# A new front for a two-layer backbone: weight units of the modulation behind the chunk products

## The chip, the cores and the metric
One core of one Trainium2 chip runs the kernel. The metric is the device time in microseconds (us) of one execution.

## What is computed
A diffusion backbone of two layers over 256 latent and 256 context tokens of width 1024, in float32. Cut to what matters:

```python
for i in range(DEPTH):                       # 2
    sh_m, sc_m, g_m, sh_f, sc_f, g_f = split(silu(c) @ ada_w[i] + ada_b[i])      # and the same for c_ctx
    u_lat = rms_norm(h_lat, norm_mix[i]) * (1 + sc_m) + sh_m                     # u_ctx in the same way
    if i == 0:   # S5: per direction, 64 groups of 16 channels, 64 complex states
        lam_bar = exp(lam * step); b_bar = (lam_bar - 1) / lam * b
        h = linear_recurrence(b_bar @ u, lam_bar)   # latent starts from the final context state
        y = real(c_mat @ h) summed over directions + d * u_lat
        z = gelu(y); y_lat = z * sigmoid(z @ glu_w + glu_b)
    else:        # centred pooling, windows 2, 4, 8, 16
        y_lat = pool_mixer(u_lat)
    h_lat = h_lat + g_m * y_lat
    ffn = swiglu if i == 0 else moe_swiglu   # dense 2816; 8 experts of 3584, top 2
    h_lat = h_lat + g_f * ffn(rms_norm(h_lat, norm_ffn[i]) * (1 + sc_f) + sh_f)
return rms_norm(h_lat, norm_final)
```

## The kernel before, in words
The program is written by hand: each engine has its own stream of instructions in a fixed order, and semaphores join them. The front is everything up to the GLU of layer 0. After it come the dense SwiGLU (weights through a ring of six slots of 1 MB, each split by ScalarE, `high`, and VectorE, `low`, into two parts), the pooling layer, and the experts.

*Modulation weights.* The product of the two conditions with `ada_w` is cut into 48 units of 1 MB (`ada(first, last)`; eight units make a block of 2048 columns). SyncE loads them in order into a ring of NADA = 3 slots, each load after the unit three before it has been used. TensorE takes the units between other steps, in the order written at the end of its setup. VectorE adds the bias (`mod_add`), and ScalarE's queue writes the sums to DRAM (`mod_out`), from where rows are read back spread over the partitions.

*The S5 mixer.* Each stream is cut into 32 chunks of eight tokens, and the 64 groups into eight batches b of eight groups. VectorE makes the powers of lam_bar by a series and squarings, then the discretised B (L1160 to L1191). `p_table(b)` makes the products of B and the powers (six operations, L1200 to L1205); TensorE transposes them (`p_transpose`, L786) into `E_sb`, and ScalarE empties the banks (`p_evac`, L471). u is normalised and modulated by VectorE in token order (L1237, L1238), transposed, written to DRAM and read back by chunk positions (`u_evac`, L490). `e_matmul(b)` (L810) makes the chunk sums: these are the chunk products. `e_evac(b)` puts them in `e_sb` (L503, L506). `scan(h)` runs over 62 chunk steps for one half of the groups (L1278 to L1284). `g_table` makes C times the powers, on GpSimd for six batches and on VectorE for two. `kernels(b)` (L833) makes the impulse responses inside a chunk; they go to DRAM (L512) and come back as Toeplitz blocks (`toeplitz_in`, L522), which `inside(b)` (L843) multiplies with u. `from_states(h)` (L855) adds what the starting state of each chunk gives. Gelu (L541) and a DRAM round trip of z follow, then transposes (L912), the GLU product (L924) and its elementwise work.

*Two halves.* The G tables, `e_sb`, `M_sb` and the banks have room for half of the groups, so the steps from p_table to gelu run for groups 0 to 31 and then for 32 to 63. The order on TensorE is written out by hand, the units among the steps:

```python
            ada(8, 10)
            e_matmul(0)
            p_transpose(2)
            ada(10, 13)
            e_matmul(1)
            p_transpose(3)
            ada(13, 16)
            e_matmul(2)
            e_matmul(3)
            ada(16, 24)
```

Of the kernel before, what the change touches and what calls it, by code (L numbers as in the profile page):

```python
# [18 lines left out]

# [4 lines left out]
P = 128  # L24
D = 1024
# [19 lines left out]
NADA = 3  # L45
# [5 lines left out]
def build(nc, x_in, ctx_in, cond_in, ada_w, ada_b, norm_mix, norm_ffn, norm_final,  # L51
          lam_re, lam_im, log_step, b_re, b_im, c_re, c_im, d_skip, glu_w, glu_b,
          pool_w, pool_b, pool_scale, w_gate, w_up, w_down, router, e_gate, e_up, e_down,
          consts, pool_mat, out):
# [4 lines left out]
    mod_d = nc.dram_tensor("mod_scratch", (2, 2, NMOD * D), F32).ap()  # L59
# [6 lines left out]
    with ctx:  # L66
# [8 lines left out]
        def at(o, *dims, of=None):  # L75
            n = 1
            for d in dims:
                n *= d
            v = (of or mem)[:, o:o + n]
# [15 lines left out]
        era = [s5_mem]  # L95
# [9 lines left out]
        G_re = take(HG, CH, GW)  # L105
        G_nim = take(HG, CH, GW)
        E_off = o[0]
        E_sb = take(2, BG, 2, P)
        b_raw = at(E_off, 2, GROUPS, GW, of=s5_mem)
        e_off = o[0]  # L110
        e_sb = take(2 * NCH, 2, HG)
        bc = at(e_off, 4, D, of=s5_mem)
        U_off = o[0]
        U_sb = take(GROUPS, 2 * NCH)
        tmp = at(U_off, 32, GROUPS, of=s5_mem)
        M_off = o[0]
        M_sb = take(2, BG, P)
        S_rhs = take(2, HG, NCH)
        ut = at(M_off, 2, TT, D, of=s5_mem)
        P_re = take(BG, CH, GW)  # L120
        P_im = take(BG, CH, GW)
        C_sb = take(2, GROUPS, GW)
        Bp_sb = take(2, GROUPS, GW)
        Bb_sb = take(2, GROUPS + 1, GW)
        pw = take(4, GROUPS, CH)
        T_sb = take(4, 2, 240)
        T_mid = take(4, 2, GW)
        DU_off = o[0]

        y_in = take(BG, CH, GW)  # L130
        y_sb = take(CH, BG * GW)
        stage = at(DU_off, 4, 512, of=s5_mem)
        N_off = o[0]
        tmpP = take(BG, CH, GW)
        tmpG = take(BG, CH, GW)
        Npow = at(N_off, CH + 1, 2, GROUPS, of=s5_mem)
        LT = take(2, 2, GROUPS)
        sc4 = take(2, 2, HG)
        sc2 = take(2, HG)
        D_sb = take(GROUPS // 4)  # L140
        DD = take(GROUPS // 4, GW)
        adab = take(2, 512)
        mod_sb = take(512)
        cs = take(2, KT, 2)
        assert o[0] <= TOTAL - NADA * 2048, o[0]
        ring_a = at(TOTAL - NADA * 2048, NADA, 2048, of=s5_mem)

# [45 lines left out]
        ADA_UNITS = 2 * 3 * KT  # L193

# [38 lines left out]
        def _(sp):  # L233
            sp.dma_start(at(0, 4, P), consts).then_inc(S("consts_in"), 16)
            sp.dma_start(cs[:, 0], cond_in).then_inc(S("cond_in"), 16)
            for j, src in enumerate((lam_re, lam_im, log_step)):
                sp.dma_start(tmp[:, j], src).then_inc(S("lam_in"), 16)
            for j, src in enumerate((b_re, b_im)):
                sp.dma_start(b_raw[:, j], src).then_inc(S("b_in"), 16)
            for j, src in enumerate((c_re, c_im)):  # L240
                sp.dma_start(C_sb[:, j], src).then_inc(S("c_in"), 16)
            sp.dma_start(D_sb, d_skip).then_inc(S("d_in"), 16)
            sp.dma_start(hlat, x_in.rearrange("(t p) n -> p t n", p=P)).then_inc(S("x_in"), 16)
            sp.dma_start(ut[:, 1], ctx_in.rearrange("(t p) n -> p t n", p=P)).then_inc(S("x_in"), 16)

            for n in range(ADA_UNITS):
                l, r, k = n // (3 * KT), n // KT % 3, n % KT
                if n >= NADA:
                    sp.wait_ge(S("ada_used"), n - NADA + 1)
# [1341 lines left out]
```

## Time and profile before

| | |
|---|---|
| median of 3 runs | 1745.69 us (1739.82 to 1749.05) |
| the profiled execution | 1746.83 us |
| its span, first to last instruction | 1745.3 us |
| mean granted TensorE clock | 0.883 of full |
| TensorE matmul busy | 1392.6 us, 80% |
| VectorE busy | 1274.4 us, 73% |
| ScalarE busy | 885.0 us, 51% |
| GpSimd busy | 140.3 us, 8% |
| moved by DMA | 494.70 MB |

Busy times are of the profiled execution. Matmuls are pipelined, so that a busy TensorE is not one at its peak. In rows, PE is TensorE, DVE is VectorE, ACT is ScalarE, POOL is GpSimd and SP is SyncE; a q behind the name means its queue of issued transfers. A float32 product shows as two matmul records.

### The profile page before, as it was taken

The numbers are of one execution on the slowest core, as the hardware profiler recorded it, in microseconds if no ns is written. First come the engines' busy times: TensorE is split into PE (matmuls) and PEld (weight loads), VectorE is DVE, ScalarE is ACT, GpSimd is POOL, SyncE is SP. The second block draws the span as 40 slices with busy tenths as digits, with TensorE's granted clock in tenths as the row PEclk, the third lists the DMA queues.
The fourth block names the chain that finished last, engine by engine and source line by source line (L and its number), as shares of the span: only waits on it lengthen the run. The fifth ranks groups of instructions, "written<-read, shape, count | busy, mean of one in ns | idle before, by whom it ended". The sixth has DMA issues, their size and how long they took to land.

```text
span 1745.3 us, 19100 instructions
## 1 busy us (share of the span) xinstructions
PE 1392.6 (80%) x7554; PEld 1122.9 (64%) x7554; DVE 1274.4 (73%) x1608; ACT 885.0 (51%) x704; POOL 140.3 (8%) x86
## 2 busy tenths in 40 slices
PE   3026656536499995569999999999999999999991
PEld 0014234413299994458888888888888888888881
DVE  8983657691545443639888888988988888888884
ACT  1012314211243331336777777776777767777771
POOL 2910227100000000010000000000000000000001
PEclk9557767666799997679999999999999999999996
DMA  9019874377865451239999999999999999999982
GB/s 351 19 61 168 293 181 182 120 174 250 352 261 196 170 213 74 108 147 385 380 381 385 366 401 379 361 407 373 376 391 370 394 374 366 407 374 365 382 316 86
DMA packets 96496, 494.70 MB, mean 283 GB/s; under 512 B 18864, under 2 KB 31152, under 8 KB 42896
## 3 DMA queue, kind: packets, MB, share of 16 engines
q1 hardware_dynamic: 65312, 448.18, 66.3%
q10 hardware_dynamic: 25568, 24.25, 6.6%
q0 software_dynamic: 5520, 20.97, 3.1%
q8 instruction: 62, 1.02, 0.2%
q14 instruction: 34, 0.28, 0.0%
HBM read 473.42 MB, written 19.96 MB: 283 GB/s over the span
## 4 chain that ended last, share of the span: by engine, by line
PE 74%; DVE 13%; DMA 6%; ACT 3%; ACTq 3%; issue 1%; POOL 0%; DVEq 0%; POOLq 0%; SPq 0%
PE bank L1031 12%; PE bank L1035 12%; PE bank L1032 12%; PE bank L1058 6%; PE bank L1059 6%; PE bank L1063 6%; PE bank L940 3%; PE bank L941 2%; PE bank L945 2%; DMA s_mem<-kernel_scratch 2%; PE bank L924 2%; PE bank L1043 1%; ACTq L490 1%; PE bank L843 1%; PE bank L967 1%; PE bank L968 1%
## 5 line engine op out<-in xcount | busy, mean ns | idle before, releaser
L1365 DVE TENSOR_TENSOR w_lo<-weight_ring,w_hi 128x2048 fp32r<-128x2048 f32 x369 | 824.1, 2286 | 76.7 <-ACT w_hi L591 76.1
L591 ACT ACTIVATE w_hi<-weight_ring 128x2048 fp32r<-128x2048 f32 x369 | 685.6, 1915 | 56.8 <-PE bank L1063 54.3
L1031 PE MATMUL bank<-w_hi,x_hi 128*128 128x512 f32 x896 | 355.9, 397 | 1.4 <-DVE x_lo L1484 1.4
L1032 PE MATMUL bank<-w_hi,x_lo 128*128 128x512 f32 x896 | 350.2, 391 | 0.0
L1035 PE MATMUL bank<-w_lo,x_hi 128*128 128x512 f32 x896 | 240.7, 391 | 1.2 <-DVE w_lo L1365 1.2
L1035 PEld LDWEIGHTS bank<-w_lo,x_hi 128*128 128x128 f32 x896 | 168.7, 188 | 36.9 <-DVE w_lo L1365 1.7
L1031 PEld LDWEIGHTS bank<-w_hi,x_hi 128*128 128x128 f32 x896 | 169.1, 189 | 36.0 <-DVE x_lo L1484 1.8
L1032 PEld LDWEIGHTS bank<-w_hi,x_lo 128*128 128x128 f32 x896 | 169.2, 189 | 33.4
L1058 PE MATMUL bank<-w_hi,h_hi 128*128 128x512 f32 x448 | 175.2, 391 | 1.4 <-DVE h_lo L1479 1.4
L1059 PE MATMUL bank<-w_hi,h_lo 128*128 128x512 f32 x448 | 174.4, 389 | 0.0
L701 ACT ACTIVATE late_mem<-bank 128x512 f32<-128x512 f32 x56 | 33.5, 598 | 189.5 <-PE bank L1035 189.5
L1063 PE MATMUL bank<-w_lo,h_hi 128*128 128x512 f32 x448 | 119.8, 389 | 0.0
L771 PE MATMUL bank<-s_mem 128*2 128x512 f32 x384 | 65.9, 805 | 57.9 <-DMA s_mem<-ada_w 57.1
L786 PE MATMUL bank<-common_mem,s_mem 128*128 128x128 f32 x128 | 26.5, 378 | 104.6 <-DVE s_mem L1205 86.7
L1058 PEld LDWEIGHTS bank<-w_hi,h_hi 128*128 128x128 f32 x448 | 84.1, 188 | 18.9 <-DVE h_lo L1479 1.6
L1063 PEld LDWEIGHTS bank<-w_lo,h_hi 128*128 128x128 f32 x448 | 84.1, 188 | 17.6
L1059 PEld LDWEIGHTS bank<-w_hi,h_lo 128*128 128x128 f32 x448 | 84.1, 188 | 17.2
L786 PEld LDWEIGHTS bank<-common_mem,s_mem 128*128 128x128 f32 x128 | 21.0, 195 | 112.1 <-DVE s_mem L1205 90.7
L940 PE MATMUL bank<-x_hi,w_hi 128*128 128x256 f32 x352 | 87.9, 289 | 1.4 <-DVE x_lo L1375 1.4
L941 PE MATMUL bank<-x_lo,w_hi 128*128 128x256 f32 x352 | 87.7, 288 | 0.0
L381 POOL DMA_DIRECT2D expert_rows<-late_mem x8 | 4.3, 538 | 948.6 <-ACT late_mem L716 948.6
L1479 DVE TENSOR_TENSOR h_lo<-bank,h_hi 128x512 fp32r<-128x512 f32 x56 | 38.7, 691 | 55.9 <-ACT h_hi L709 55.9
(249 smaller groups left out, 1524.0 us busy)
## 6 DMA issues: line engine op xcount, KB each, us to landing
weight_ring<-e_gate SPq DMA_DIRECT2D x112, 1024.0 KB, 7.3
weight_ring<-e_up SPq DMA_DIRECT2D x112, 1024.0 KB, 8.0
weight_ring<-e_down SPq DMA_DIRECT2D x112, 1024.0 KB, 7.1
s_mem<-ada_w SPq DMA_DIRECT2D x48, 1024.0 KB, 7.4
weight_ring<-w_gate SPq DMA_DIRECT2D x11, 1024.0 KB, 4.9
weight_ring<-w_up SPq DMA_DIRECT2D x11, 1024.0 KB, 5.8
weight_ring<-w_down SPq DMA_DIRECT2D x11, 1024.0 KB, 4.9
expert_rows<-late_mem POOLq DMA_DIRECT2D x1, 8192.0 KB, 24.3
```

Source lines behind the costliest of these rows:

```text
L591: nc.scalar.activation(w_hi[:, u % NPIECE], ring[:, u % NSLOT], ACT.Copy).then_inc(S("high"), 1)
L771: ins = mm(bank[n % 2][32 * q:32 * q + 2, :], cs[:, 1, k], ring_a[:, u % NADA, q * 512:(q + 1) * 512], start=k == 0, stop=k == KT - 1, til ...
L786: ins = tr(psum(2 + n % 2, 4, P)[:, i], t[:, g].rearrange("p k h -> p (k h)"), ident)
L940: mm(dst[f], wh[:, k, F[f]], x_hi[:, k], start=f == 0 and k == 0, stop=False)
L941: mm(dst[f], wh[:, k, F[f]], x_lo[:, k], start=False, stop=False)
L1031: mm(dst, x_hi[:, 4 * half + k, 0:P], wh[:, k], start=half == 0 and k == 0, stop=False)
L1032: mm(dst, x_lo[:, 4 * half + k, 0:P], wh[:, k], start=False, stop=False)
L1035: ins = mm(dst, x_hi[:, 4 * half + k, 0:P], wl[:, k], start=False, stop=half == 1 and k == 3)
L1058: mm(bank[4 + h][:, :], h_hi[:, 2 * half + f], wh[:, f, cols], start=c == 0 and half == 0 and f == 0, stop=False)
L1059: mm(bank[4 + h][:, :], h_lo[:, 2 * half + f], wh[:, f, cols], start=False, stop=False)
L1063: ins = mm(bank[4 + h][:, :], h_hi[:, 2 * half + f], wl[:, f, h * 512:h * 512 + 512], start=False, stop=c == NF1 - 1 and half == 1 and f == 1)
L1365: tt(w_lo[:, u % NPIECE], ring[:, u % NSLOT], w_hi[:, u % NPIECE].bitcast(F32), SUB).then_inc(S("low"), 1)
```

## The change
Only the front and the memory it uses are rewritten; from the transposes ahead of the dense SwiGLU on, the engines do the same work. In words:

- All 64 groups are handled in one pass. `s5_mem` is laid out anew, with tables that lie over others whose use is past (G over E; C over `hlat`, so that x is read a second time).
- u: x and ctx are transposed by a product with a diagonal of the inverse norms (`x_transpose`), and ScalarE modulates them in channel order (`modulate`), with scale and shift taken from the first block by transposes instead of a DRAM round trip.
- The factor of the discretised B is moved into the tables of C (`V_tab`). Complex products are made with three real ones. E tables: five operations a batch on VectorE. G tables: three, all on VectorE; the chunk kernels and the state products then take three and four products where they took two.
- GpSimd makes only the sums of the kernels and the D term, and its queue carries the kernels to DRAM, the bias rows and the modulation rows.
- The scan is a tree over the 32 context chunks and then 31 single steps.
- SyncE's queue carries the u and U copies. Eight units are loaded into four slots at the start; the later 40 use two slots. No unit stands between the chunk products; later ones stand between pairs of `kernels`, between the `inside` steps, ahead of and behind `from_states`, and between the GLU's four quarters.

TensorE's order and that of SyncE, ScalarE, GpSimd and VectorE, cut:

```diff
-NADA = 3
+NADA = 4
+NRING = 2
...
+        def ada_slot(u):
+
+            if u < KT:
+                return u % NADA, u // NADA + 1
+            return 2 + u % 2, (u - KT) // 2 + 3
...
+            ada_load(0, KT)
+            sp.wait_ge(S("xn_pe"), KT)
             for j, src in enumerate((c_re, c_im)):
                 sp.dma_start(C_sb[:, j], src).then_inc(S("c_in"), 16)
...
+            for k in range(KT):
+                sp.wait_ge(S("u_mod"), 2 * (k + 1))
+                sp.dma_start(u_d[k * 8:(k + 1) * 8].rearrange("g h b a -> (g h) (b a)"), xnT[:, k]).then_inc(S(f"u_out{k // 4}"), 16)
...
+            ada_load(KT, 31)
...
+            sp.wait_ge(S("m_done"), 8)
+            sp.dma_start(glu_sb[:, 0:KT - 1], glu_v[:, 0:KT - 1]).then_inc(S("glu_in"), 16)
+            sp.wait_ge(S("mod_out"), 128)
+            sp.dma_start(glu_sb[:, KT - 1:KT], glu_v[:, KT - 1:KT]).then_inc(S("glu_in"), 16)
+            sp.dma_start(hlat, x_in.rearrange("(t p) n -> p t n", p=P)).then_inc(S("x_again"), 16)
+            ada_load(31, ADA_UNITS)
...
+            bias_in(1)
...
+            pool.wait_ge(S("G_ready"), 8)
...
+                kernels_sum(b)
+            kernels_to_dram(0)
...
+            kernels_to_dram(1)
+            mod_out(1)
+            bias_in(2)
+            mod_out(2)
+            for n in range(3, 6):
+                bias_in(n)
+                mod_out(n)
...
+            xn_evac()
+            act.wait_ge(S("pow_ready"), 1)
+            powers_out(pwE, Npow[:, 1:CH + 1, 0], "W_out")
...
+            mod_evac(0)
+            modulate()
+            for b in range(6):
+                E_evac(b)
             e_evac(0)
...
+            E_evac(6)
             e_evac(1)
...
+            E_evac(7)
+            act.wait_ge(S("V_ready"), 1)
+            powers_out(pwG, V_tab[:, :, 0], "V_out")
+            for b in range(2, 8):
+                e_evac(b)
+            for b in range(4):
+                kernels_evac(b)
+            kernels_evac(4)
+            kernels_evac(5)
             toeplitz_in(0)
+            kernels_evac(6)
+            kernels_evac(7)
+            mod_evac(1)
+            start_states(1, 0, 1)
+            toeplitz_in(1)
             toeplitz_in(2)
...
+            start_states(2, 1, 16)
+            toeplitz_in(3)
+            mod_evac(2)
+            start_states(3, 16, 28)
+            start_states(4, 28, NCH)
             y_gelu(0)
...
+            mod_evac(3)
...
+            mod_evac(4)
...
+            mod_evac(5)
...
+            ada(0, 4)
+            x_transpose()
+            ada(4, 8)
+            mod_transpose()
+            for b in range(6):
+                E_transpose(b)
+            e_matmul(0)
+            E_transpose(6)
+            e_matmul(1)
+            E_transpose(7)
+            for b in range(2, 8):
+                e_matmul(b)
+            u = 8
+            for b in range(0, 8, 2):
                 kernels(b)
...
+                kernels(b + 1)
+                ada(u, u + 2)
+                u += 2
+            ada(u, u + 3)
+            u += 3
+            for b in range(8):
+                inside(b)
+                if b < 7:
+                    ada(u, u + 1)
+                    u += 1
+            ada(u, 31)
             from_states(0)
...
             from_states(1)
+            ada(31, 35)
...
                 ins.then_inc(S("glu_pe"), 1)
+                ada(35 + 3 * j, 38 + 3 * j)
+            ada(47, ADA_UNITS)
 
             pe.wait_ge(S("u1_ready"), 2)
+            pe.wait_ge(S("mod_row"), 6)
...
+            for b in range(8):
+                tt(K1, over(B_dif, b), by(pwE, 0, b), MUL)
...
+                link(tt(E_re, over(B_nim, b), by(pwE, 1, b), MUL))
+                tt(E_re, E_re, K1, ADD).then_inc(S("E_re"), 1)
...
+                link(tt(E_im, over(B_re, b), by(pwE, 2, b), MUL))
+                tt(E_im, E_im, K1, SUB).then_inc(S("E_im"), 1)
...
+            for b in range(8):
+                lead = (0, 0, 2, 4, 8, 10, 14, 16)[b]
+                if lead:
+                    dve.wait_ge(S("e_bank"), lead)
+                G = G_tab(b)
+                for j, src in enumerate((C_sum, C_sb[:, 0], C_sb[:, 1])):
+                    ins = tt(G[:, j], over(src, b), by(pwG, j, b), MUL)
+                ins.then_inc(S("G_ready"), 1)
...
+            for step in (1, 2, 4, 8, 16):
+                pairs = NCH // (2 * step)
...
+            for a in range(1, NCH):
+                i = NCH - 1 + a
+                prev = h0 if a == 1 else e_sb[:, i - 1]
+                link(tt(sc, prev.unsqueeze(2).to_broadcast([P, 2, 2, GROUPS]), LT, MUL))
+                link(tt(sc[:, 0], sc[:, 0], e_sb[:, i], ADD))
+                ins = tt(e_sb[:, i], sc[:, 0], sc[:, 1], ADD)
```

## Rows read from the trace of the kernel before

**Rows 1.** Windows: us, busy of PE, PEld, DVE, ACT, POOL, clock, DMA, GB/s.

```profile
0.00:45.00 45.00, 13.10 (x64) 0.88 (x64) 37.15 (x103) 8.59 (x13) 14.21 (x11) 0.95 0.92 351
45.00:98.00 53.00, 0.00 (x0) 0.00 (x0) 52.24 (x26) 0.20 (x1) 45.98 (x18) 0.50 0.02 6
...
660.00:1745.30 1085.30, 993.16 (x4478) 822.30 (x4476) 875.28 (x550) 714.29 (x510) 16.33 (x24) 0.95 0.86 336
```

**Rows 2.** The chain that ended last, two longest pieces of the front: start, us, what.

```profile
210.83 18.28 DMA s_mem<-kernel_scratch
...
353.44 9.72 DMA kernel_scratch<-s_mem
```

**Rows 3.** Timeline of VectorE: start us, us, engine, line, operation, operands.

```profile
5.84 0.23 DVE L1115 SCALAR_TENSOR_TENSOR s_mem<-s_mem 128x64 f32<-128x64 f32 x1
...
13.21 0.42 DVE L1128 TENSOR_TENSOR s_mem<-s_mem 128x256 f32<-128x256 f32 x1
13.67 0.29 DVE L1129 TENSOR_TENSOR s_mem<-s_mem 128x128 f32<-128x128 f32 x1
...
27.28 0.23 DVE L1153 COPY s_mem<-s_mem 128x128 f32<-128x128 f32 x1
...
54.43 3.36 DVE L1187 TENSOR_TENSOR s_mem<-s_mem 128x1024 f32<-128x1024 f32 x1
...
89.94 2.99 DVE L1200 TENSOR_TENSOR s_mem<-s_mem 128x1024 f32<-128x1024 f32 x1
...
110.76 1.22 DVE L1201 TENSOR_TENSOR s_mem<-s_mem 128x1024 f32<-128x1024 f32 x1
```

**Rows 4.** Timeline of TensorE's matmuls.

```profile
19.08 1.89 PE L771 MATMUL bank<-s_mem 128*2 128x512 f32 x8 [19.08 <-DMA s_mem<-ada_w]
...
152.28 7.09 PE L810 MATMUL bank<-s_mem 128*128 128x64 f32 x32 [4.77 <-DMA s_mem<-u_scratch]
...
184.66 3.79 PE L810 MATMUL bank<-s_mem 128*128 128x64 f32 x32
...
229.16 6.18 PE L843 MATMUL bank<-s_mem 128*32 128x128 f32 x32 [10.62 <-DMA s_mem<-kernel_scratch]
...
267.56 6.21 PE L855 MATMUL bank<-s_mem 128*32 128x128 f32 x128 [5.37 <-ACT s_mem L537]
...
375.14 4.57 PE L843 MATMUL bank<-s_mem 128*32 128x128 f32 x29 [21.56 <-DMA s_mem<-kernel_scratch]
```

**Rows 5.** Timeline of ScalarE and of its queue.

```profile
186.70 1.05 ACT L503 ACTIVATE s_mem<-bank 64x512 f32<-64x512 f32 x1 [5.71 <-PE bank L810]
187.77 1.05 ACT L506 ACTIVATE s_mem<-bank 64x256 f32<-64x256 f32 x2
...
363.19 21.06 ACTq L522 DMA_DIRECT2D s_mem<-kernel_scratch  x16
...
407.89 1.06 ACT L541 ACTIVATE s_mem<-s_mem 128x1024 f32<-128x1024 f32 x1 [13.28 <-DVE s_mem L1294]
```

**Rows 6.** Windows while U, then Toeplitz blocks, are read; columns as in rows 1.

```profile
158.00:162.00 4.00, 3.31 (x15) 2.75 (x14) 0.00 (x0) 0.00 (x0) 0.00 (x0) 0.50 1.39 95
...
364.00:368.00 4.00, 0.00 (x0) 0.00 (x0) 4.00 (x35) 0.00 (x0) 0.00 (x0) 0.50 1.15 128
```

**Rows 7.** One line's transfers: the 48 loads of modulation weights, L250.

```profile
DMA to landing us min/median/max: 4.7/7.4/16.2
```

**Rows 8.** Timeline from the GLU product to the first SwiGLU product.

```profile
418.07 3.77 PE L912 MATMUL bank<-common_mem,late_mem 128*128 128x128 f32 x16 [11.53 <-DMA late_mem<-z_scratch]
422.53 29.61 PE L924 MATMUL bank<-glu_sb,late_mem 128*128 128x512 f32 x64 [0.69 <-ACT late_mem L611]
...
453.44 3.69 ACT L591 ACTIVATE w_hi<-weight_ring 128x2048 fp32r<-128x2048 f32 x2
...
461.73 1.06 ACT L423 ACTIVATE late_mem<-common_mem 128x1024 f32<-128x1024 f32 x1 [3.38 <-DVEq L1349]
...
478.43 0.58 PE L940 MATMUL bank<-x_hi,w_hi 128*128 128x256 f32 x1 [1.41 <-DVE x_lo L1375]
```

More of the change, by code:

```diff
@@ L135, in build, with G_tab @@
[L135 to L146, printed above, removed]
+        FORM = BG * CH * GW
+        def G_tab(b):
+            return at(3 * FORM * b, 3, BG, CH, GW, of=s5_mem)
@@ new lines, in ada_load @@
+            def ada_load(first, last):
+                for u in range(first, last):
+                    l, r, k = u // (3 * KT), u // KT % 3, u % KT
+                    slot, loads = ada_slot(u)
+                    if u >= NADA:
+                        sp.wait_ge(S("ada_used"), u - (NADA if u < KT else NRING) + 1)
+                    sp.dma_start(ring_a[slot], ada_w[l, k * P:(k + 1) * P, r * 2048:(r + 1) * 2048]).then_inc(ada_full[slot], 16)
+            ada_load(0, KT)
+            sp.wait_ge(S("xn_pe"), KT)
@@ new lines, in kernels_to_dram @@
+            def kernels_to_dram(h):
+                pool.wait_ge(S("T_ready"), 4 * (h + 1))
+                for q in range(4):
+                    pool.dma_start(t_d[h * HG + q:(h + 1) * HG:4].rearrange("m h n -> h m n"),
+                                   T_sb[32 * q:32 * q + GW].rearrange("p b j n -> p (b j) n")).then_inc(S("t_out"), 16)
+            bias_in(1)
+            pool.wait_ge(S("d_in"), 16)
+            pool.wait_ge(S("ident_in"), 16)
+            pool.wait_ge(S("G_ready"), 8)
@@ new lines, in _ @@
+            squares(hlat, junk[:, 0:2], small[:, 0:2], "sq0")
+            squares(ctx_rows, junk[:, 2:4], small[:, 2:4], "sq0")
+            act.wait_ge(S("sq0"), 4)
+            act.wait_ge(S("clear"), 2)
+            nc.scalar.activation(small[:, 4:8], small[:, 0:4], ACT.Sqrt, bias=small[:, 8:9], scale=1.0 / D).then_inc(S("rt0"), 1)
+            act.wait_ge(S("inv0"), 1)
+            act.wait_ge(S("ident_in"), 16)
+            for j in range(4):
+                nc.scalar.activation(diag[:, j], ident, ACT.Copy, scale=small[:, 4 + j:5 + j]).then_inc(S("diag"), 1)
@@ new lines, in kernels_evac, with start_states @@
+                copy(T_b[:, :, 0:P], back, "T_copied")
+                copy(T_b[:, :, P:240], ahead[:, :, GW:P], "T_copied")
+                copy(T_mid[:, b], ahead[:, :, 0:GW], "T_copied")
+            def start_states(k, a0, a1):
+                act.wait_ge(S("states"), k)
+                for r, sign in ((0, 1.0), (1, -1.0)):
+                    if a0 == 0:
+                        pairs = ((S_rhs[0:64, r, :, 0], h0[0:64, r]), (S_rhs[64:P, r, :, NCH - 1], h0[64:P, r]))
+                    else:
+                        src = e_sb[:, NCH - 1 + a0:NCH - 1 + a1, r].rearrange("p i g -> p g i")
+                        pairs = ((S_rhs[0:64, r, :, a0:a1], src[0:64]), (S_rhs[64:P, r, :, NCH - a1:NCH - a0], src[64:P][:, :, ::-1]))
+                    for dst, v in pairs:
+                        nc.scalar.activation(dst, v, ACT.Copy, scale=sign).then_inc(S("S_out"), 1)
@@ L908, in transpose_rows @@
+            def transpose_rows(src, done, read, base, first=0):
                 for j in range(4):
@@ new lines, in _ @@
+            tt(V_tab, V_tab, V_part, ADD).then_inc(S("V_ready"), 1)
+            dve.wait_ge(S("V_ready"), 1)
+            for (rows, re), (_, im) in zip(halves(V_tab[:, :, 0]), halves(V_tab[:, :, 1])):
+                by_k = [pwG[rows, j].rearrange("p g k -> p k g") for j in range(3)]
+                tt(by_k[1], im, re, SUB)
+                link(stt(by_k[2], re, -1.0, im, MUL, SUB))
+            dve.wait_ge(S("c_in"), 32)
+            link(tt(C_sum, C_sb[:, 0], C_sb[:, 1], ADD))
+            dve.wait_ge(S("V_out"), 2)
```

828 lines of the change are left out of this document (345 added, 483 removed).

## Prediction

> **What bounds the kernel now.** I read three views in this order. First the windows: the front (layer 0's state-space mixer up to its GLU) takes the first 478 us and from there the clock, TensorE and the transfers are close to full; the diff leaves that tail as it is, so only the start of the first SwiGLU product at 478.43 has to move [rows 1, 8]. Second the chain that ended last: inside the front it runs through VectorE tables, then through waits for the DRAM round trips of the Toeplitz kernels, 9.7 us to write and 18.3 us to read [rows 2]. Third the engines in order of time. From 45 to 98 us VectorE is busy 52 of 53 us and GpSimd 46, and TensorE does nothing: while both work on the same kind of operands, a 128x1024 product takes VectorE 3.36 us, alone it takes 1.22 [rows 1, 3]. So the front is a string of latencies, no engine's total.
>
> **The change, part by part.** Clock times are from the span's start; "before" reached the same points as the rows say.
>
> *To the first table.* The powers chain ran 5.84 to 27.28 [rows 3]. The new one has fewer, shorter steps of the same 0.1 to 0.4 us rows (five rounds of three for six of four, and squarings on single columns): about 17 us from 4.3, done at 21.4. The first weight unit arrived at 19.08 behind 4.3 MB [rows 4]; it now stands behind 3.1 MB, 3 us less: 15.8. Four units, then 32 transposing products, at 0.12 us a record (3.79 us for 32) [rows 4], 64 records: 25 to 34. ScalarE then copies the powers (two 64x512 at 1.05) [rows 5]: 36.4, where the E tables start; the tables of before started at 89.94 [rows 3] because VectorE did the discretised B first, at the contended price. That work is gone, replaced by three real products for a complex one.
> The second four units, sum, transposes and 16 modulating copies of 256 columns at 0.33 (between 0.26, a quarter of 1.06 for 1024, and 0.53, half of 1.05 for two with long strides) [rows 5] give u at 46.6. Its 2 MB return in 256-byte runs at 95 GB/s with the transfer engines full [rows 6]; with no weight units beside them I take 105: 20 us, half at 58, all at 68. Hidden: tables take longer.
>
> *E tables.* Eight of five 1.22 us operations: 6.1 each, 49 in all [rows 3], plus 4 us where the second table waits for ScalarE busy modulating and for products placed between transposes: 36.4 + 53 = 89.3.
>
> *Chunk products, no unit between.* Per table TensorE needs 3.79 us at full clock, 7.1 at half [rows 4]; ScalarE empties two banks at 1.05 + 1.05 each, 4.3 us [rows 5]. ScalarE sets the pace, six tables from 99 to 125. Taking weight units out of this stretch is worth nothing by itself; the cover is VectorE: after 7.7 us for the G coefficients (some 20 small operations, 4, and three of 1.22), 4 for halves and C sum, 24 products at 1.17 = 28 us: 89.3 + 39.7 = 129. Without that cover a unit here would cost 1.05 us.
>
> *Kernels and their round trip.* Evacuations wait for all G tables: 129 to 134, sums 0.8, GpSimd issues the writes: 9.7 us and 1.4 for the first issue before [rows 2], I add 1.5 for a queue the trace does not show with this transfer (bounds: nothing, and another 9.7): 147.5, and 149 after two evacuations. The new scan (tree: 12 operations at 1.22, 12 shorter ones 5.8, four squarings of the factor 4.4, 25 us; then 31 steps of 0.46 + 0.32 + 0.32 by the rows of 0.42 and 0.29) [rows 3] ends at 190 and is not late: its readers come at 231.
>
> *Toeplitz products.* Before, a first call of eight reads landed 12 us after issue with no weights around it (363.19 to 375.14), and the read behind 229.16 took 18.3 us with weights beside it [rows 2, 4, 5]. A call is 1.05 MB in 512-byte runs, at 128 GB/s 8 to 9 us of all engines [rows 6]. Four calls, 0.5 MB of kernels and units 16 to 20 at 2.6 us each come due together. Units 16 to 18 stand ahead of the first product: unit 16 is loading from 153 on, 18 only once 16 is used: 168. Two products and unit 19 (3.1 and 1 to 1.9 us) end at 175, which releases call three; call two is through at 183 (149 + 34 of transfers), call three at 197, call four, issued at 190, at 210. Last two products and a unit: 217.
> The Trainium skill (DMA: Bandwidth & Descriptors, Specifications) puts the smallest transfer for line rate at 512 bytes. By it these calls would run near 351 GB/s and the stage end some 20 us sooner; the 512-byte row at 128 GB/s contradicts it, and I go by the row.
>
> *Weights behind.* 32 of the 40 units after the eighth now come behind the kernel products, with two slots for three. A load took 4.7 / 7.4 / 16.2 us (least, median, most) with up to three in flight [rows 7]. With two and nothing else moving I take 5 us, nearer the least: bounds 4.7 and 7.4. Units 26 to 30 before the state products: 2 ready, 28 and 29 at +7, 30 at +14.5: 231.5. State products are 256 records a half, for 128 in 6.2 us at half clock, 4 at full [rows 4]: 10 + 8: 249.5. Gelu to transposes took 407.89 to 418.07 [rows 5, 8], one more operation now: 11.2, plus 4.5 for the transposes: GLU at 265. Units 31 to 34 fit beneath.
> *Moved waits and transfers.* Bias rows and modulation rows (24 and 24 of a few KB) go from ScalarE's queue to GpSimd's; each is needed a block of units later, 20 us or more, so I cost them at nothing; without that lead a block would end some 3 us later. In ScalarE's order the copy of the third block's row stands ahead of the last state copies: it waits for unit 23, near 201, holds 7.6 us of copies, all done at 209 with the states needed at 231. The fifth block's copy stands ahead of the sigmoids and holds them to unit 39, near 294; the last sigmoid is the one that counts. SyncE now also carries the u and U copies, GLU weights (3.5 MB) and a second read of x (1 MB, since C lies on it); they are issued near 225 to 232, behind unit 30, and needed at 260 and later.
> GLU took 29.6 [rows 8]. Now three units follow each quarter: two are ready, the third's load starts when the first is used, 1.05 + 5 + 1.5: 7.6 us, three times ahead of the last quarter, 22.8, and 2 us each for a restart at half clock: 29.6 + 22.8 + 6 = 58.4. Last quarter ends at 323.4.
>
> *Into SwiGLU.* SyncE issues the ring's first transfers only behind unit 47, issued when 45 is used: 325.5. Five MB (46, 47, pool weights, gate, up) at 351 GB/s [rows 1] are 15 us: 340.5. ScalarE converts both pieces ahead of the squares (in order; it did so at 453.44, ring long full) [rows 8]: 1.9, first square 1.05, second starts 343.5. From there to the first product it took 478.43 - 461.73 = 16.7 [rows 8]: 360.2. TensorE's new wait for unit 47's row (about 337, copied after the square root) is met before the transposes.
>
> Saving 478.4 - 360.2 = 118.2 us. On the profiled execution, 1746.83 with a span of 1745.3, that gives 1628.6; it lies 1.1 above the median of the runs shown, so **1628 us**.
>
> **Rivals.**
> 1. *Everything lands early.* Loads at 4.7, GpSimd's queue costing nothing, Toeplitz reads overlapped: about 2 + 1.5 + 15 + 4 (two restarts at half clock fewer), -22: 1606. For: the first 45 us ran at 351 GB/s [rows 1]; against: the front was never without waits.
> 2. *Two slots stream badly.* Each of some 13 exposed loads costs 7.4 instead of 5 (+31) and GpSimd's writes the other bound (+8): 1667. For: the median; against: it was measured with three in flight.
> 3. *Half clock through the front.* From 45 to 98 the granted clock was 0.50 [rows 1]. If the gaps hold TensorE at 1.2 GHz, the GLU alone grows by 29.6 minus the 6 I counted, chunk products by 6 x 2.8, mostly exposed at VectorE's end only by 8: 1628 + 24 + 8 = 1660. Against: long products brought the clock up inside one block (7.1 then 3.8 us). The Trainium skill (TensorE: Matmul & The Clock Gate, HAM oscillation) says that repeated waits for transfers make each block start throttled; that is this rival's mechanism, and weight waits inside the GLU are its place.
> 4. *Slower than before: the weight stream becomes the path.* With two slots, a unit costs (landing + 1.9) / 2. From 129 to the SwiGLU there are 38 loads and some 25 us behind the last; to pass 478 each must take 8.5 us, a landing above 15.1. At the row's most, 16.2 us, the units end at 129 + 38 x 9.05 = 473 and the kernel at 1765. Against: that was the most of 48 loads, the median half of it. At 0.03 it is the case in which the sign turns.
> 5. *The change doesn't shift the front*: tables late because ScalarE's order (modulate ahead of E copies, coefficients ahead of chunk copies) serialises them. Each such point is 8 to 15 us; all three give 1655.
>
> **How the numbers follow.** Forecast within 15 us: 0.48; rival 1 0.15; rival 2 0.17; rival 3 0.10; rival 5 0.07; rival 4 0.03. The range leaves out rival 4 and the far ends of 1 and 2: 1600 to 1668. A measurement of this kernel tells about 0.5%, 9 us, from no change. Every case but rival 4 is far past it; of their 0.97 I give 0.01 each to "slower" and "same" for what I overlooked: faster 0.95, same 0.01, slower 0.04.
>
> **What would show it.** After: first E table near 36 us, eighth near 89, 1.22 us operations and an idle GpSimd; chunk products paced by ScalarE's 4.3 us; all G tables near 129; last Toeplitz product near 217; state products waiting for a weight unit, not for the scan; GLU quarters 14 to 16 us apart; ScalarE waiting for the ring's first piece near 340; first SwiGLU product near 360 and from there the same 1267 us as before. The forecast is wrong if the tables start late, if reads beside weights take over 20 us a call, or if the tail changes length.

## The result, and the profile after

The new kernel takes 1663.7 us (median of 4 runs, 1655.65 to 1667.19), the kernel before 1743.36 beside it: a ratio of 0.9534, 95% interval 0.9486 to 0.9581. It is 80 us faster. The forecast said 118 (1628 us, range 1600 to 1668): sign and range held, and the point lies 36 us too low. The profiled execution took 1655.65 us with a span of 1654.0.

First the windows of the new kernel, one for each stage; the columns are those of [rows 1].

```profile
0.00:45.00 45.00, 20.47 (x148) 9.97 (x148) 31.43 (x90) 25.21 (x48) 0.20 (x4) 0.99 0.76 300
45.00:98.00 53.00, 34.80 (x180) 30.33 (x181) 42.84 (x51) 29.22 (x50) 0.00 (x0) 0.62 0.84 106
98.00:143.00 45.00, 45.00 (x341) 44.88 (x341) 35.01 (x31) 28.55 (x40) 2.25 (x4) 0.51 0.01 1
143.00:164.00 21.00, 15.90 (x504) 8.71 (x481) 20.38 (x25) 3.29 (x14) 14.09 (x16) 0.84 0.70 234
164.00:232.00 68.00, 38.72 (x439) 19.83 (x440) 36.50 (x110) 21.21 (x30) 10.47 (x24) 0.75 1.08 271
...
294.00:349.00 55.00, 43.70 (x144) 14.96 (x144) 3.30 (x4) 3.75 (x6) 4.00 (x8) 0.88 0.51 186
...
386.30:1654.00 1267.70, 1174.52 (x5762) 994.78 (x5762) 958.77 (x603) 782.45 (x562) 16.38 (x24) 0.96 0.83 321
```

The last row answers to the tail of [rows 1, 8]: 1267.7 us for 1266.9. All of the gain is in the front: its last row starts at 386.30 where it started at 478.43. Look at 98 to 143: TensorE is busy all 45 us, at a granted clock of 0.51, while the transfers move 1 GB/s. Then 164 to 232 has the transfer engines full.

VectorE in order of time, the first table, the wait in the second, the two waits in the last G tables, and the scan:

```profile
35.53 1.23 DVE L1249 TENSOR_TENSOR s_mem<-s_mem 128x1024 f32<-128x1024 f32 x1 [9.00 <-ACT s_mem L465]
...
51.25 1.22 DVE L1258 TENSOR_TENSOR s_mem<-s_mem 128x1024 f32<-128x1024 f32 x1 [6.05 <-PE bank L878]
...
92.08 1.23 DVE L1259 TENSOR_TENSOR s_mem<-s_mem 128x1024 f32<-128x1024 f32 x1
...
132.72 1.22 DVE L1298 TENSOR_TENSOR s_mem<-s_mem 128x1024 f32<-128x1024 f32 x1 [6.49 <-PE bank L890]
...
139.54 1.23 DVE L1298 TENSOR_TENSOR s_mem<-s_mem 128x1024 f32<-128x1024 f32 x1 [3.33 <-PE bank L890]
...
147.45 1.53 DVE L1308 TENSOR_TENSOR s_mem<-s_mem 128x1024 f32<-128x1024 f32 x1
```

TensorE from the second chunk products to the first SwiGLU product; the 7.09 and 3.79 us, the Toeplitz, state and GLU products of [rows 4, 8] have their successors here:

```profile
90.55 3.68 PE L890 MATMUL bank<-s_mem 128*128 128x64 f32 x32
...
192.81 2.42 PE L922 MATMUL bank<-common_mem,s_mem 128*32 128x128 f32 x15
...
215.40 3.41 PE L922 MATMUL bank<-common_mem,s_mem 128*32 128x128 f32 x15 [4.53 <-DMA common_mem<-kernel_scratch]
...
247.77 7.18 PE L933 MATMUL bank<-s_mem 128*32 128x128 f32 x240
...
274.39 1.88 PE L846 MATMUL bank<-s_mem,common_mem 2*2 2x512 f32 x8 [6.55 <-DMA s_mem<-ada_b]
...
288.12 1.89 PE L836 MATMUL bank<-s_mem,common_mem 128*2 128x512 f32 x8 [8.45 <-DMA s_mem<-ada_w]
...
294.14 7.13 PE L987 MATMUL bank<-glu_sb,late_mem 128*128 128x512 f32 x16 [0.69 <-ACT late_mem L669]
...
307.05 1.89 PE L836 MATMUL bank<-s_mem,common_mem 128*2 128x512 f32 x8 [3.95 <-DMA s_mem<-ada_w]
...
340.06 9.21 PE L987 MATMUL bank<-glu_sb,late_mem 128*128 128x512 f32 x16
...
386.30 0.58 PE L1006 MATMUL bank<-x_hi,w_hi 128*128 128x256 f32 x1 [1.41 <-DVE x_lo L1393]
```

And the chain that ended last, between 90 and 200 us: start, us, what.

```profile
98.65 40.87 PE bank L890 x192
...
149.54 1.12 POOL s_mem L379
...
157.68 5.84 DMA kernel_scratch<-s_mem
...
168.39 10.47 DMA s_mem<-ada_w
...
180.95 10.16 DMA s_mem<-ada_w
```

GpSimd in between, the products for the skip matrix and one of the small sums:

```profile
143.22 6.24 POOL L396 TENSOR_TENSOR s_mem<-common_mem 32x256 f32<-32x256 f32 x4 [42.02 <-DVE s_mem L1298]
...
151.81 1.30 POOL L379 TENSOR_TENSOR s_mem<-s_mem 128x32 f32<-128x32 f32 x1
```

The chain of [rows 2] ran through Toeplitz reads and writes. This one runs 41 us through the chunk products, then through weight units that land 10 us after the previous one left their slot, while the Toeplitz blocks are read. Behind them the same kind of wait returns with every unit without cover: TensorE waits 77.2 us in all for weights, 25 times. Of these 18.4 us are the first four units, before anything else could start; behind the chunk products it is 58.8 us in 21 waits. How far each point is behind the forecast says where the missing 36 us went:

| point | forecast | profile | behind |
|---|---|---|---|
| last E table | 89.3 | 93.3 | 4.0 |
| all G tables | 129 | 143.1 | 14.1 |
| kernel writes issued | 134.8 | 156.0 | 21.2 |
| writes landed | 147.5 | 163.5 | 16.0 |
| first Toeplitz product | 168 | 192.8 | 24.8 |
| state products start | 231.5 | 247.8 | 16.3 |
| GLU starts | 265 | 294.1 | 29.1 |
| last GLU quarter ends | 323.4 | 349.3 | 25.9 |
| first SwiGLU product | 360.2 | 386.3 | 26.1 |

26.1 and 0.8 in the tail make 1655 of the forecast's 1628.6. The other 8 us to the median are what one execution differs from the next, and the granted clock goes with it: the four took 1655.65, 1660.85, 1666.56 and 1667.19 us at mean clocks of 0.905, 0.904, 0.898 and 0.900. In this profile the second chunk products stood at full clock (3.68 us); in the profiles of four late slots and of the early ring below, the same up to there, they took 6.93 and the last six began at 104.8 instead of 98.5.

### The profile page after: what moved, and what is told of

Read it like the earlier page. It is cut to its first block, busy times and chain, and to the rows that moved or that the text cites. A ratio compares the mean times of both kernels' runs of the same rounds, so it can differ in the third digit from the quotient of the medians.

```text
span 1654.0 us, 19636 instructions
## 1 busy us (share of the span) xinstructions
PE 1419.4 (86%) x8150; PEld 1145.7 (69%) x8150; DVE 1149.6 (70%) x935; ACT 910.5 (55%) x770; POOL 57.5 (3%) x98
## 4 chain that ended last, share of the span: by engine, by line
PE 80%; DMA 8%; DVE 6%; ACT 2%; issue 1%; POOL 1%; SPq 1%; ACTq 0%; DVEq 0%; POOLq 0%
PE bank L1098 12%; PE bank L1102 12%; PE bank L1099 12%; PE bank L1125 6%; PE bank L1126 6%; PE bank L1130 6%; DMA s_mem<-ada_w 5%; PE bank L890 3%; PE bank L1006 3%; PE bank L1007 3%; PE bank L1011 3%; PE bank L987 2%; PE bank L836 2%; PE bank L1110 1%; PE bank L1033 1%; PE bank L1034 1%
## 5 line engine op out<-in xcount | busy, mean ns | idle before, releaser
L465 ACT ACTIVATE s_mem<-bank 128x512 f32<-128x512 f32 (+5 forms) x119 | 66.0, 604 | 123.5 <-PE bank L846 43.7
L836 PE MATMUL bank<-s_mem,common_mem 128*2 128x512 f32 x384 | 66.2, 777 | 77.2 <-DMA s_mem<-ada_w 77.2
L836 PEld LDWEIGHTS bank<-s_mem,common_mem 128*2 128x2 f32 x384 | 7.1, 84 | 117.6 <-DMA s_mem<-ada_w 80.3
L1006 PEld LDWEIGHTS bank<-x_hi,w_hi 128*128 128x128 f32 x352 | 69.4, 197 | 2.2 <-DVE x_lo L1393 1.8
```

What stands on the lines that cost most here:

```text
L465: nc.scalar.activation(dst, src, ACT.Copy).then_inc(S(name), n)
L836: ins = mm(bank[n % 2][32 * q:32 * q + 2, :], cs[:, 1, k], ring_a[slot][:, q * 512:(q + 1) * 512], start=k == 0, stop=False, tile_position ...
L1006: mm(dst[f], wh[:, k, F[f]], x_hi[:, k], start=f == 0 and k == 0, stop=False)
```

## Experiments

Each ran with the kernel before on the same chip. The medians of before lay between 1743.1 and 1744.8 in all groups, so the medians can be set beside the new kernel's 1663.7.

### What holds the clock down in the chunk products

**Single units between the products.**

```
 for b in range(2, 8):
     e_matmul(b)
+    if b < 7:
+        ada(u, u + 1)      # u from 8; five fewer later
+        u += 1
```

> The new kernel with one weight unit behind each of the chunk products of batches 2 to 6, five units fewer later (the last pair of kernels is followed by two, the three extra ones are gone). Theory 1 (the clock): in the new kernel's trace 192 records of chunk products took 41.0 us at a granted clock of 0.50 because nothing but them ran; with units between, the clock is full and the stretch from 98.5 takes 26 to 32 us, G tables done near 133 instead of 143, and with three weight waits of 10 us ahead of the Toeplitz products gone the kernel is 10 to 20 us faster than the new one (1645 to 1653). Rival (the products themselves are slow in this layout): they stay at 0.21 us a record, the units add 5 to 9 us there, G tables later, and the total is within 5 us of the new kernel's 1663.7.

```profile
109.83 7.09 PE L890 MATMUL bank<-s_mem 128*128 128x64 f32 x32
116.84 1.88 PE L836 MATMUL bank<-s_mem,common_mem 128*2 128x512 f32 x8
```

1667.47 us (1643.7 to 1668.02), ratio 0.9527 [0.9463, 0.959]: the same as the new kernel. Chunk products of about 7.09 us with a unit of 1.88 between each pair, granted clock 0.50 throughout; the stretch is 10 us longer (51.1 for 41.0) and the five units saved behind it pay for that. In this profile one unit between the products did not raise the clock. One of the four executions was 24 us faster than the others, at a mean clock of 0.913 for their 0.897 and 0.898. That is the time that theory 1 had given (1645 to 1653), but it was not the profiled one, so where its clock was higher is open.

**The same pause filled with products that need no load.**

```
+    if b < 7:
+        for q in range(4):
+            mm(bank[0][32 * q:32 * q + 2, :], cs[:, 1, 0], U_sb[:, 8 * q:8 * q + 8], ...)
```

> The new kernel with four products of the condition column with 512 columns of U behind each of the chunk products of batches 2 to 6, written to a bank that is overwritten later: the work of a unit without its load; the weight units stay where they are. Theory 1 (the clock): clock full for most of the stretch, 41.0 us become 28 to 34, G tables near 135, total 5 to 10 us under the new kernel. Rival (layout, not clock): 41.0 us become 46 or more, total same or up to 5 us slower.

1679.58 us, 0.9632 [0.9601, 0.9664]. Again 7.09 us each at 0.50. The 9.4 us put into the chunk stretch cost 16 in the medians: here nothing hid what was added to the stretch, and the runs don't show where the rest of the 16 arises. The run above has a stretch of the same length, so the two together price five units taken out of the later stream: 12 us.

**Kernel products between.**

```
     e_matmul(b)
+    if b == 3:
+        kernels(0)
+        kernels(1)
```

> The products of the first two Toeplitz tables (192 records each, 3.3 us at full clock, 4.6 at half) stand behind chunk products 3, all else as in the new kernel. Theory 1 (something other than more chunk products has to run on TensorE before the clock rises; in the new kernel it rose inside the first of these passes, behind 41 us of chunk products at 0.50): tables 2 and 3 take 7.1 us each at 0.50, the two passes 9, tables 4 to 7 take 3.8 each at 1.00; all G tables at 137 where the new kernel has 143, and the two passes no longer stand behind them, so the time falls by 6 to 10 us, to 1654 to 1658. Rival (the clock stays at 0.50 whatever stands there, or falls again in the next chunk products): tables 4 to 7 at 7.1 us, G tables at 150, two passes saved later: 0 to 5 us slower than the new kernel, 1664 to 1669.

1663.1 us, 0.9547 [0.9513, 0.9582]: neither gain nor loss. The timeline of TensorE shows each side half right:

```profile
102.93 13.75 PE L890 MATMUL bank<-s_mem 128*128 128x64 f32 x64
116.61 3.84 PE L907 MATMUL bank<-s_mem 64*32 64x128 f32 x191
...
121.65 3.79 PE L890 MATMUL bank<-s_mem 128*128 128x64 f32 x32
125.93 18.70 PE L890 MATMUL bank<-s_mem 128*128 128x64 f32 x96 [0.50 <-ACT s_mem L465]
```

The clock rose inside other products, held for one table (3.79 us), and fell again inside the next three (18.7 us, where full clock would give 11.4), with TensorE busy all the time but for the 0.50 us ahead of them.

**Blocks of three units' worth**, thrown away, ahead of tables 2, 4 and 6:

```
+    for q in range(12 if b in (2, 4, 6) else 0):
+        mm(bank[0][32 * (q % 4):32 * (q % 4) + 2, :], cs[:, 1, 0], U_sb[:, ...], ...)
     e_matmul(b)
```

> Adds work that is thrown away: twelve wide products (as many as three weight units issue) ahead of each of chunk products 2, 4 and 6, on data that is there. Single ones between the products left the clock at 0.50. Theory 1 (in the kernel before, blocks of three units stood ahead of its chunk products at 1.00, and the length of the block is what counted): the first block takes 5.7 us at 0.50, the tables 3.8 us at 1.00 and later blocks 2.9: 23 + 11.5 = 34.5 us where the new kernel has 41: 5 us faster, 1656 to 1661. Rival (no block does it; before, it was the pauses and transposes between): 41 + 17 us, all at 0.50, about 17 us slower, 1679 to 1683.

```profile
101.01 4.29 PE L951 MATMUL bank<-s_mem,common_mem 128*2 128x512 f32 x24
105.23 3.79 PE L890 MATMUL bank<-s_mem 128*128 128x64 f32 x32
109.56 4.10 PE L890 MATMUL bank<-s_mem 128*128 128x64 f32 x32 [0.54 <-ACT s_mem L465]
...
127.30 3.79 PE L890 MATMUL bank<-s_mem 128*128 128x64 f32 x32
131.57 4.08 PE L890 MATMUL bank<-s_mem 128*128 128x64 f32 x32 [0.49 <-ACT s_mem L465]
```

The mechanism held: all six tables at 1.00, paced by ScalarE as the prediction had it, the stretch 34.6 us with its fill, for 41. The time did not: 1664.67 us, 0.9554 [0.9514, 0.9593]. From the start of the stretch the kernel writes were issued 51.1 us later, for 57.5 in the new kernel, and the state products came after 148.0, for 149.3: of 6.4 us gained 5.1 are gone between the two, where TensorE waits for weight units and Toeplitz reads. The half clock is real, but the 6.4 us that were left of its cure after the fill's own time did not reach the end. What a full clock without the fill would give was not measured.

What decides the clock stays open. It is not the kind of product alone: in the profile of four late slots below, with the new kernel's code up to there, it rose inside the first of the six tables (granted clock 1.00 from 108 to 110 us) and was back at 0.50 in the second:

```profile
104.86 4.57 PE L909 MATMUL bank<-s_mem 128*128 128x64 f32 x32
110.19 34.36 PE L909 MATMUL bank<-s_mem 128*128 128x64 f32 x160 [0.76 <-ACT s_mem L484]
```

### The weight stream

**A quarter of each load from unit 8 on** (256 KB for 1 MB; the modulation rows are then made partly of old weights, no work on the engines changes):

```
-sp.dma_start(ring_a[slot], ada_w[l, k * P:(k + 1) * P, r * 2048:(r + 1) * 2048])...
+sp.dma_start(ring_a[slot][:, 0:2048 if u < KT else 512], ada_w[..., r * 2048:r * 2048 + (2048 if u < KT else 512)])...   # KT = 8
```

> The new kernel with only a quarter of each weight unit loaded from unit 8 on (256 KB instead of 1 MB, the rest of the slot keeps older weights), so that the modulation is not the real one: the price of the stream of weights behind the chunk products. Theory 2: the stream sets the path from the kernels' DRAM trip on (77 us of TensorE's idle time ended by a load in the trace): state products start 20 to 30 us earlier, GLU quarters 4 us closer each, SwiGLU pieces earlier: 45 to 60 us faster, near 1610. Rival: the Toeplitz reads and the states set it, and only the GLU's waits go: 15 to 20 us.

1624.44 us, 0.9315 [0.9285, 0.9346]: 39 us below the new kernel, under the expected 45 to 60 and well over the rival's 15 to 20. (The 77 us in the expectation hold the 18.4 before the first products, which this edit leaves.) Its chunk products stayed at half clock (6.93 and 41.06 us at 0.50), and the state products started at 233.9, where I had forecast 231.5.

**Units 31 to 34 behind z's transposes** (they stood ahead; ScalarE's copy of that block's row moves with them):

```
  from_states(1)
- ada(31, 35)
  ...
  transpose_rows(z_tok, "zt_done", "zt_out", 0, 2)
+ ada(31, 35)
```

> The new kernel with units 31 to 34 behind z's transposes instead of ahead of them, and ScalarE's copy of that block's row behind its copies of zT. Theory 3: the transposes waited 10 us for unit 34 after z had landed near 279, so z is transposed under the loads; but the GLU still stands behind unit 34, so only the transposes' 4 us are gained. Rival: unit 34's load was slow because of z and its rows beside it, and moves as well: 8 to 10 us.

1663.86 us, 0.9542 [0.9509, 0.9575]: nothing. The transposes then waited 9.95 us for z's own way through DRAM, and the units were no longer covered by it. Both ends lie close together here.

**Real units in pairs ahead of tables 2, 4 and 6**, six fewer behind:

```
 for b in range(2, 8):
+    if b % 2 == 0:
+        ada(u, u + 2)      # 8 and 9, 10 and 11, 12 and 13
+        u += 2
     e_matmul(b)
```

> Real weight units in pairs ahead of chunk products 2, 4 and 6 (units 8 to 13), nothing behind Toeplitz products 0 and 1: 6 units pass through while no transfer ran in the new kernel. Theory 1 (a long enough block of wide products raises the clock, as the blocks of three units' worth did, behind which all six tables stood at 3.8 to 4.1 us and 1.00; a pair is enough, and the units come off the stream behind, which sets the later part): stretch 38 us, G tables within 3 us of the new kernel, and six units fewer behind, of which the stream is relieved at 4 us each less what DMA traffic of others now meets: 15 to 22 us faster than the new kernel, 1642 to 1649. Rival (a pair is too short, the clock stays at 0.50): stretch 41 + 11 = 52 us, as with single units, 1664 to 1668.

```profile
103.16 2.93 PE L836 MATMUL bank<-s_mem,common_mem 128*2 128x512 f32 x16
106.02 3.79 PE L890 MATMUL bank<-s_mem 128*128 128x64 f32 x32
...
130.61 5.78 PE L890 MATMUL bank<-s_mem 128*128 128x64 f32 x32 [0.48 <-ACT s_mem L465]
```

1648.61 us (1640.99 to 1656.47), 0.9481 [0.9439, 0.9523]: 15 us faster than the new kernel by the medians, though the two intervals overlap. In this profile the clock rises inside the first pair and holds to the last table, where it falls (5.78 us). TensorE waits for none of the six units, in a stretch in which the new kernel moved 1 GB/s. With six units fewer behind, the first Toeplitz product came at 174.2 us for 192.8 and the state products at 230.7 for 247.8.

**The same with four more products in the first block** (thrown away):

> The same with one more unit's worth of thrown away products (four) in the first block, so that it is as long as the blocks that raised the clock. Theory 1: tables 2 to 7 at 3.8 to 4.1 us, clock 1.00 from inside the first block; later pairs keep it; stretch 35 to 38 us; 15 to 22 us faster than the new kernel, 1642 to 1649, also if the pairs alone don't do it. Rival (the clock falls again behind a pair, as it did behind one pass of kernel products): 0.50 from the second or third pair on, stretch 45 to 50, 1655 to 1662. Second rival (the stream is not what the later part waits for, the chain of kernel writes, Toeplitz reads and scan is): time as the block's clock makes it, 1660 to 1665, with any clock.

1647.51 us (1644.63 to 1650.56), 0.9454 [0.9427, 0.9481]. The last table too takes 4.1 us now; the median doesn't tell the two apart. The interval of this run lies clear of the new kernel's, so the gain of about 15 us stands.

**Four slots from unit 33 on** (two more lie in room that is free once the mixer's outputs are made):

```
-            return 2 + u % 2, (u - KT) // 2 + 3
+            if u < LATE_U:                      # LATE_U = 33
+                return 2 + u % 2, (u - KT) // 2 + 3
+            i = (u - LATE_U) % 4
+            if i < 2:                           # slots 0 and 1 at new places
+                return i, (u - LATE_U) // 4 + 3
...
```

> Units from 33 on go through four slots. In the new kernel the third unit behind each of the four quarters of the gated product waited 3.95, 3.19, 4.01 and 4.11 us for its load, and unit 34 8.45 us. Theory: the stream has bandwidth and lacks slots there: 10 to 15 us gone, 1649 to 1654. Rival (the loads are the limit there, 1 MB in about 4 us each, 17 units): they wait as long in sum, 0 to 4 us gone, 1660 to 1664.

```profile
305.75 7.13 PE L1006 MATMUL bank<-glu_sb,late_mem 128*128 128x512 f32 x16 [0.69 <-ACT late_mem L688]
312.81 2.76 PE L855 MATMUL bank<-s_mem,common_mem 128*2 128x512 f32 x24
315.50 7.13 PE L1006 MATMUL bank<-glu_sb,late_mem 128*128 128x512 f32 x16
...
343.14 3.61 PE L855 MATMUL bank<-s_mem,common_mem 128*2 128x512 f32 x32
```

1639.6 us, 0.9403 [0.9373, 0.9432]: 24 us, twice what I had expected. The gated product runs from 305.75 to 343.2, 37.5 us for 55.1. All four waits of 3 to 4 us are gone, and without them every quarter takes 7.13 us, for 7.13, 7.74, 8.83 and 9.21: each wait had also cost the clock, which the expectation left out. The last unit comes with the last quarter, and the way from its end to the first SwiGLU product is 7 us shorter.

**The ring's first two pieces ahead of unit 40:**

```
+ ada_load(31, 40)
+ sp.wait_ge(S("y_done"), 2)
+ for slot, src in ((0, w_gate), (1, w_up)):
+     sp.dma_start(ring[:, slot], src[0]).then_inc(full[slot], 16)
+ ada_load(40, ADA_UNITS)
```

> The first gate and up pieces of the dense SwiGLU (1 MB each) are loaded ahead of unit 40 and not behind unit 47. ScalarE waited 13.67 us for the first of them in the new kernel. Theory: the wait ends, units 40 to 47 come up to 8 us later, and the first SwiGLU product starts about 8 to 13 us earlier: 1651 to 1656. Rival (the two pieces only trade places with the units: the same bytes before the same product): within 4 us of the new kernel, 1660 to 1667.

1655.12 us, 0.9491 [0.9454, 0.9528]: 8.6 us by the medians, with an interval that overlaps the new kernel's. The profiles support a gain of this kind: from the end of the last GLU quarter to the first SwiGLU product it takes 26.3 us for 37.0. ScalarE no longer waits for the pieces. In the new kernel:

```profile
364.33 1.91 ACT L648 ACTIVATE w_hi<-weight_ring 128x2048 fp32r<-128x2048 f32 x1 [13.67 <-DMA weight_ring<-w_gate]
```

With the pieces early:

```profile
365.32 3.69 ACT L650 ACTIVATE w_hi<-weight_ring 128x2048 fp32r<-128x2048 f32 x2
```

**Together**, pairs and four slots, then with the early ring as well:

> Two of the edits together: weight units in pairs ahead of chunk products 2, 4 and 6, and four slots from unit 33 on. By themselves they gave 15 and 24 us against the new kernel's 1663.7. Theory (they relieve two different stretches, up to the state products and behind them): the sum, 1622 to 1629. Rival (both are ways to the same stream of 48 MB, which then is bound by its own rate): half of the smaller is lost, 1630 to 1640.

> The same with the first gate and up pieces ahead of unit 40, worth 8.6 us by itself. With four slots ScalarE waits only 6.44 us for the gate piece. Theory: that wait ends, 4 to 7 us under the run without it, 1616 to 1624. Rival (with four slots the units from 40 on are the last to come, and 2 MB ahead of them delays the sixth row of the modulation and the norm): no gain or 1 to 5 us slower than without it.

1623.87 us, 0.9307 [0.9269, 0.9344], and 1624.6 us, 0.9316 [0.9295, 0.9337]. Pairs and slots add up (15 + 24 = 39, measured 40). The ring's share is gone, as its rival had it. ScalarE without and with the early pieces:

```profile
335.18 1.91 ACT L667 ACTIVATE w_hi<-weight_ring 128x2048 fp32r<-128x2048 f32 x1 [6.41 <-DMA weight_ring<-w_gate]
...
340.46 1.04 ACT L496 ACTIVATE late_mem<-common_mem 128x1024 f32<-128x1024 f32 x1
```

```profile
333.47 3.69 ACT L669 ACTIVATE w_hi<-weight_ring 128x2048 fp32r<-128x2048 f32 x2
337.22 1.06 ACT L498 ACTIVATE late_mem<-common_mem 128x1024 f32<-128x1024 f32 x1
...
341.75 1.06 ACT L498 ACTIVATE late_mem<-common_mem 128x1024 f32<-128x1024 f32 x1 [3.38 <-DVEq L1394]
```

The 6.41 us wait for the piece is gone, but the GLU now ends 4.8 us later (332.2 for 327.4), 1.2 of it from its start and the rest from a unit that waits for its load again and a quarter of 8.83 us behind it; the second square starts at 341.75 for 340.46. The two profiles differ in the chunk stretch too. With the early ring the clock fell in spite of the pairs, in the second of the six tables:

```profile
111.29 5.92 PE L911 MATMUL bank<-s_mem 128*128 128x64 f32 x32 [0.56 <-ACT s_mem L486]
```

It rose again inside the second pair, so a pair ahead of every second table doesn't hold the clock in every execution. The version without the early ring is as fast as any that was run: 119 us under the kernel before.

## Why the prediction was right, and where it was not

**To the first table, E tables: held.** First table at 35.53 for 36.4, 1.22 us operations and GpSimd idle from 45 to 98, which ended the 3.36 us ones of [rows 3]. The copies that modulate took 0.5 us each (16 in 7.97), not 0.33; they are ahead of ScalarE's table copies, and the second table waited 6.05 us for that, where 4 were counted. VectorE waited 3.19 us more at 88.42, for transposes that stood behind the first chunk products at half clock (6.93 us); no wait was counted there.

**Chunk products, "ScalarE sets the pace": the step that failed first.** It took the full-clock price, 3.79 us, from rows that stood behind blocks of weight units, and the change takes those away. In the kernel before, the row ahead of the one at 184.66 [rows 4] is such a block:

```profile
180.28 4.45 PE L771 MATMUL bank<-s_mem 128*2 128x512 f32 x24
```

Left to themselves the products ran 41.0 us at 0.50, 6.8 a table, so TensorE set the pace, VectorE waited 6.49 and 3.33 us for freed tables, and 10 us were lost here beside the 4 from the E tables. "Taking weight units out of this stretch is worth nothing by itself" was wrong in sign: with the units back, in pairs, the same products ran at 3.8 to 4.1 us and the kernel was 15 us faster. But by the run with thrown away blocks little of these 15 us is the clock alone: with the pace restored and no unit moved, though at the cost of the blocks' own time, the kernel took 1664.67 us.

**Kernels and their round trip.** I left out GpSimd's four products for the skip matrix, which wait for all G tables (6.24 us), and its small sums took 1.11 to 1.30 us beside VectorE's tree where 0.25 to 0.27 would do: writes issued 12.9 us behind the tables, not 5.8. The writes themselves landed in 7.5 us, 5 sooner than taken. The Trainium skill (GPSIMD Engine Reference, Key points) says that GpSimd shares its SBUF interfaces with VectorE and contends with instructions that have two inputs there; the rows agree, from both sides, as VectorE's 1.22 became 1.53.

**Toeplitz products.** I let units 16 to 18 load at 5 us beside the reads. Two loads in the chain took 10.47 and 10.16, and the first product came 29.3 us behind the writes, not 20.5. What followed was shorter than forecast: from the first product to the end of the last one it took 39.1 us, where 168 to 217 gave 49. So all of these 8.8 us were caught up (231.9 for 217), and with four more units the state products were 16.3 us behind.

**Weights behind, and up to the GLU: the second failure.** "Units 31 to 34 fit beneath" did not hold: unit 31's bias is fetched only after the last state product, since it lies on a G table, and TensorE waited 6.55 us for it, with units 32 to 34 queued behind; unit 34 then waited 8.45. I had costed the moved bias rows at nothing for a lead of a block of units, and at this one the lead is none. Reordering did not help, as z's own path ends about there too. 27.2 us for 15.5.

**GLU and into SwiGLU: the sizes held** (55.1 for 58.4, then 37.0 for 36.8), and so did the reason: the third unit waits. Here the prediction had named what four slots then showed, the two-slot wait and the clock lost with it.

**The rivals.** The result lies between the numbers of rival 2 (1667) and rival 3 (1660). Rival 2's mechanism is the better supported: the stream is worth 39 us by the run with quarter loads, and slots alone 24. The loads in the chain took 5.24 to 10.47 us ahead of the GLU and 4.71 to 4.82 in it, where 5 was taken; the median of all 48 was 7.5, the rival's figure. The other part of rival 2, 8 us for GpSimd's writes, did not come. Rival 3 had the chunk products' 8 us and of the GLU's 24 only 4.4 (quarters of 7.74, 8.83 and 9.21 us for 7.13): in the chunk products the clock stayed down without any wait for a transfer. The Trainium skill (TensorE: Matmul & The Clock Gate, Part 1) says that activity releases the throttle; the trace disagrees here, as TensorE had no gap from 98.5 to 139.5 us and stayed at 0.50. Rival 5 names two orders and prices three; one appeared, the modulation ahead of the table copies, for 6.05 us.

So the 36 us are no single error. In the profile they appear as 4 in the E tables, 10 in the chunk products, 7 in the kernels' sums less 5 of a quicker landing, 9 ahead of the Toeplitz products less 10 in them, 1 in the weight units behind them, 1 in the state products, 12 ahead of the GLU, less 3 in it, and 1 in the tail, 27; the other 8 lie between the profile and the median, and 1 in the roundings. That is where the delay is seen, not what mending it is worth: the clock restored by thrown away work gave nothing, six units in the idle stretch 15 us, two more slots 24. No run tried GpSimd's 7 us, nor more slots for units 8 to 32.

That the median lies inside the range is in part luck. Its upper end, 1668, was set just above rival 2's sum, which is not the sum that happened, and three stages that came out shorter than forecast (5, 10 and 3 us) hid 18 us of misses in the others. Without them, if delays simply add up, the median would by estimate have been near 1682 (1663.7 and the 18).

## What to carry to other kernels

A duration read from the trace carries the state in which the row ran: 3.79 us was the price of these products at full clock, and the change took away the wide ones that had stood ahead of them. Before costing a move of "covering" work at nothing, ask what it did to the engine's clock and to an idle transfer queue; here it filled 40 us in which nothing else loaded, and six units there bought 15 us. When a ring of slots runs short, count the exposed waits downstream twice, once for the load and once for the clock that each pause costs.

## What the runs showed of the hardware

- TensorE, busy without a gap with chunk products (128x64) for 41 us, stayed at 1.2 GHz (granted clock 0.50). It went to 2.4 GHz inside the kernel products that followed (64x128) and, in other runs, inside blocks of two or three weight units (128x512), and fell back inside later chunk products, once in spite of a pair ahead of them (5.92 us). Single units of 1.88 us between them did not raise it in the profiled execution.
- Identical code ran at either clock: the first two chunk products took 3.68 or 6.93 us, and the first of the six tables once 4.57 us. The last six began anywhere from 98.5 to 104.8 us.
- GpSimd's 128x32 sums took 1.11 to 1.30 us beside VectorE's 128x1024 operations and mostly 0.25 to 0.27 later, beside shorter ones.
- Two 1 MB weight loads in the chain took 10.47 and 10.16 us beside Toeplitz reads, and 4.71 to 4.82 in the GLU; a quarter of the bytes in all 40 loads from unit 8 on let the whole kernel end 39 us sooner.
